# Layer 1's gate and second-norm modulation computed in layer 1's attention instead of layer 0's

### What is the reference?

```python
for l in range(DEPTH):
    need_ctx = l < DEPTH - 1
    sh1, sc1, g1, sh2, sc2, g2 = split(silu(c) @ w_mod[l] + b_mod[l], 6)      # w_mod[l] is 1024 x 6144
    sh1c, sc1c, g1c, sh2c, sc2c, g2c = split(silu(c_ctx) @ w_mod[l] + b_mod[l], 6)
    h_lat = modulate(rmsnorm(x, norm_mix[l]), sh1, sc1)
    h_ctx = modulate(rmsnorm(xc, norm_mix[l]), sh1c, sc1c)
    y_lat, y_ctx = mixer(h_lat, h_ctx, ...)       # input projection, attention A and B, output projections
    x = x + g1 * y_lat
    h_lat = modulate(rmsnorm(x, norm_ffn[l]), sh2, sc2)
    # in layer 0 the same for the context; then the routed experts
    x = x + g2 * grouped_moe(h_lat, ...)
return rmsnorm(x, final_norm)
```

### Which lines change?

`MOD_SETS` gives layer 0 the sets 1, 2, 3 and layer 1 the sets 4, 5 (layer 1's first gates and second norm, and its second gates). Layer 0 computes its twelve chunks in turns 1 to 18, at the same turns as before; layer 1 computes its eight chunks in turns 1 to 8, one each turn. Both layers now load their first gates at the end of attention. The bookkeeping of the slots follows: the expert weights' slots 0, 3, 4 are now weight slots 2, 0, 1.

```diff
+MOD_SETS = (tuple(range(1, MSETS + 1)), tuple(range(MSETS + 1, DEPTH * MSETS)))
...
+        ORDER = [([mod_block(0, c) for c in range(MCHUNKS)] if l == 0 else []) + list(B_IN) + [B_LORA]
+                 + [mod_block(g, c) for g in MOD_SETS[l] for c in range(MCHUNKS)] + list(range(4, BLOCKS))
+                 for l in range(DEPTH)]
...
-        pslot = [w_view(0), wide(z_flat[:, 0:4096]), wide(carve(9216, 4096)), w_view(1), w_view(2),
+        pslot = [w_view(2), wide(z_flat[:, 0:4096]), wide(carve(9216, 4096)), w_view(0), w_view(1),
                  wide(hT[:, :, :].rearrange("p k t -> p (k t)")), wide(carve(13312, 4096))]
-        PSLOT_OF_W = (0, 3, 4)
+        PSLOT_OF_W = (3, 4, 0)
...
-        def set_turn(n):
-
-            return 8 * (n // 5) + (1, 2, 4, 5, 7)[n % 5]
-
-        def set_end(g):
-            return set_turn(MCHUNKS * g - 1) + 1
+        def set_turn(l, n):
+
+            return n + 1 if l else 8 * (n // 5) + (1, 2, 4, 5, 7)[n % 5]
+
+        def set_end(l, g):
+            return set_turn(l, MCHUNKS * (MOD_SETS[l].index(g) + 1) - 1) + 1
...
-                    if l == 0 and done < MCHUNKS * (MSETS * DEPTH - 1) and v == set_turn(done):
-                        modulation(1 + done // MCHUNKS, done % MCHUNKS)
+                    if done < MCHUNKS * len(MOD_SETS[l]) and v == set_turn(l, done):
+                        modulation(MOD_SETS[l][done // MCHUNKS], done % MCHUNKS)
                         done += 1
...
-                    if l == 0:
-                        for g in range(1, MSETS * DEPTH):
-                            if v == set_end(g):
-                                modulated(g)
+                    for g in MOD_SETS[l]:
+                        if v == set_end(l, g):
+                            modulated(g)
...
                 if l:
                     inverse_root(S, NT, 1)
-                    load_gates(l, 0)
...
-                if l == 0:
-                    pool.wait_ge(s_mrow_sp, 64 * (MSETS * DEPTH - 1))
-                    load_gates(0, 0)
+                pool.wait_ge(s_mrow_sp, 64 * MOD_SETS[l][-1])
+                load_gates(l, 0)
                 barrier("pool", pool)
```

More of the change, by code:

```diff
@@ L343, in mod_block, with blocks_in, layer_of, mods_in @@
             return MOD_B + g * MCHUNKS + c
[L345 to L348, removed]
+        ORDER = [([mod_block(0, c) for c in range(MCHUNKS)] if l == 0 else []) + list(B_IN) + [B_LORA]
+                 + [mod_block(g, c) for g in MOD_SETS[l] for c in range(MCHUNKS)] + list(range(4, BLOCKS))
+                 for l in range(DEPTH)]
+        def blocks_in(l, s):
+            return sum(at % 3 == s for at in range(len(ORDER[l])))
         def slot_of(l, b):
             at = ORDER[l].index(b)
-            return at % 3, FIRST[l] + at // 3 + 1
-        def mods_in(s, last):
-            return sum(b >= MOD_B and at % 3 == s for at, b in enumerate(ORDER[0][:last + 1]))
+            return at % 3, (blocks_in(0, at % 3) if l else 0) + at // 3 + 1
+        def layer_of(g):
+            return 0 if g <= MSETS else 1
+        def mods_in(l, s, last):
+            return (sum(b >= MOD_B and at % 3 == s for at, b in enumerate(ORDER[l][:last + 1]))
+                    + (mods_in(0, s, len(ORDER[0])) if l else 0))
         def mod_used(g, c):
-            at = ORDER[0].index(mod_block(g, c))
-            return w_used[at % 3], mods_in(at % 3, at)
+            l = layer_of(g)
+            at = ORDER[l].index(mod_block(g, c))
+            return w_used[at % 3], mods_in(l, at % 3, at)
         def mod_view(s):
@@ L900, in wait_block_used @@
                 if prev >= MOD_B:
-                    sp.wait_ge(w_used[s], mods_in(s, at - 3))
+                    sp.wait_ge(w_used[s], mods_in(l, s, at - 3))
                 elif prev in B_IN:
@@ L917, in _ @@
                     s, n = slot_of(l, b)
-                    if l == 0 and at >= 3 and ORDER[l][at - 3] == mod_block(MSETS * DEPTH - 1, MCHUNKS - 1):
-                        store_modulation(sp, MSETS * DEPTH - 1)
+                    if at >= 3 and ORDER[l][at - 3] == mod_block(MOD_SETS[l][-1], MCHUNKS - 1):
+                        store_modulation(sp, MOD_SETS[l][-1])
                     wait_block_used(l, at)
@@ L923, in _ @@
                         if g and c == MCHUNKS - 1:
-                            if g > 1:
+                            if g > MOD_SETS[l][0]:
                                 store_modulation(sp, g - 1)
@@ L951, in _ @@
                     expert_of = [sp.value_load(ids[0:1, r:r + 1], min_val=0, max_val=E - 1) for r in range(E)]
-                for at, (w, t, half) in enumerate(LOADS[l]):
-                    s, n = expert_load(l, w, t, half)
+                for at, (name, t, half) in enumerate(LOADS[l]):
+                    s, n = expert_load(l, name, t, half)
                     r = unit(l, t)[half]
@@ L959, in _ @@
                     elif l and s in PSLOT_OF_W:
-                        wait_block_used(l, len(ORDER[l]) + PSLOT_OF_W.index(s))
+                        w = PSLOT_OF_W.index(s)
+                        wait_block_used(l, next(n for n in range(len(ORDER[l]), len(ORDER[l]) + 3) if n % 3 == w))
                     elif l and s == SLOTS - 2:
@@ L965, in _ @@
                     if l:
-                        rows = a[w][l, r].rearrange("(p k) n -> p k n", p=P)
+                        rows = a[name][l, r].rearrange("(p k) n -> p k n", p=P)
                     else:
-                        rows = a[w][l].rearrange("e (p k) n -> e p k n", p=P)[bass.ds(expert_of[r], 1)].rearrange(
+                        rows = a[name][l].rearrange("e (p k) n -> e p k n", p=P)[bass.ds(expert_of[r], 1)].rearrange(
                             "e p k n -> p (e k) n")
-                    dst = down_view(pslot[s]) if w == "w_expert_down" else pslot[s]
+                    dst = down_view(pslot[s]) if name == "w_expert_down" else pslot[s]
                     sp.dma_start(dst, rows).then_inc(p_full[s], 16)
@@ L1010, in modulation @@
             def modulation(g, c):
-                s, full = slot_of(0, mod_block(g, c))
+                s, full = slot_of(layer_of(g), mod_block(g, c))
                 pe.wait_ge(w_full[s], 16 * full)
```

### What did one profiled run look like?

The page is one execution under the profiler, slowest core; times in us unless marked ns, Lnnn a source line. Parts: engine busy times, 40 slices in busy tenths (PEclk is TensorE's granted clock), DMA queues, the critical chain, the costliest instruction groups (busy, mean ns, idle before and its releaser), DMA issues. The chain is left out here.

```text
span 1472.7 us, 14465 instructions
## 1 busy us (share of the span) xinstructions
PE 1144.8 (78%) x5687; PEld 686.2 (47%) x5687; DVE 503.5 (34%) x1074; ACT 369.1 (25%) x784; POOL 146.3 (10%) x235
## 2 busy tenths in 40 slices
PE   3399889949997961999898935978798749777881
PEld 0286444538886851443333414745586623233330
DVE  0425654343334345211011036475455431000002
ACT  1233444433223220010001024445444301000001
POOL 2111122210000000010000020212100000000001
PEclk8599999979999955999999976989899869889996
DMA  9522477761311015999999961410146449999992
GB/s 341 174 93 90 190 283 277 302 253 58 115 58 57 0 58 204 427 425 427 426 428 427 407 217 38 150 58 2 57 172 235 193 170 423 428 429 427 427 405 101
DMA packets 58012, 347.95 MB, mean 236 GB/s; under 512 B 4736, under 2 KB 6800, under 8 KB 38480
## 3 DMA queue, kind: packets, MB, share of 16 engines
q1 hardware_dynamic: 46032, 300.39, 50.8%
q0 software_dynamic: 11616, 45.50, 8.1%
q10 hardware_dynamic: 288, 1.05, 0.2%
HBM read 332.66 MB, written 14.25 MB: 236 GB/s over the span
## 5 line engine op out<-in xcount | busy, mean ns | idle before, releaser
L1281 PE MATMUL bank<-wslot,arena 128*64 128x512 f32 (+1 forms) x672 | 267.5, 621 | 26.2 <-DMA hT<-in_w_expert_down 6.0
L991 PE MATMUL bank<-rounded 128*128 128x512 f32 (+2 forms) x560 | 214.3, 383 | 39.3 <-DVE rounded L1594 35.1
L992 PE MATMUL bank<-rounded 128*128 128x512 f32 (+2 forms) x560 | 212.9, 380 | 0.0
L993 PE MATMUL bank<-rounded 128*128 128x512 f32 (+2 forms) x560 | 212.9, 380 | 0.0
L1281 PE MATMUL bank<-arena 128*64 128x512 f32 (+1 forms) x416 | 196.1, 627 | 10.8 <-DMA wslot<-in_w_expert_up 4.5
L1594 DVE TENSOR_TENSOR rounded<-wslot,rounded 128x512 fp32r<-128x512 f32 (+1 forms) x176 | 114.7, 660 | 203.0 <-ACT rounded L1343 203.0
L1343 ACT CAST rounded<-wslot 128x512 fp32r<-128x512 f32 (+1 forms) x176 | 103.8, 595 | 243.5 <-PE bank L993 220.4
L1281 PEld LDWEIGHTS bank<-wslot,arena 128*64 128x64 f32 (+1 forms) x672 | 88.1, 152 | 134.8 <-issue 127.2
L991 PEld LDWEIGHTS bank<-rounded 128*128 128x128 f32 x560 | 108.2, 193 | 61.9 <-POOLq L319 18.3
L992 PEld LDWEIGHTS bank<-rounded 128*128 128x128 f32 x560 | 108.2, 193 | 19.5
L993 PEld LDWEIGHTS bank<-rounded 128*128 128x128 f32 x560 | 107.8, 193 | 19.6
(11 more groups left out here) (226 smaller groups left out, 1222.0 us busy)
## 6 DMA issues: line engine op xcount, KB each, us to landing
wslot<-in_w_mod SPq DMA_DIRECT2D x24, 2048.0 KB, 8.5
wslot<-in_w_expert_gate SPq DMA_DIRECT2D x15, 2048.0 KB, 23.6
wslot<-in_w_expert_down SPq DMA_DIRECT2D x14, 2048.0 KB, 26.4
wslot<-in_w_expert_up SPq DMA_DIRECT2D x13, 2048.0 KB, 24.7
wslot<-in_w_in SPq DMA_DIRECT2D x12, 2048.0 KB, 8.7
arena<-in_w_expert_gate SPq DMA_DIRECT2D x9, 2048.0 KB, 25.9
arena<-in_w_expert_up SPq DMA_DIRECT2D x9, 2048.0 KB, 25.3
arena<-in_w_expert_down SPq DMA_DIRECT2D x8, 2048.0 KB, 25.2
```

What stands on the lines that cost most here:

```text
L991: pe.matmul(dst, hi(k, i), w_hi[:, 0:n], start=k == 0, stop=False)
L992: pe.matmul(dst, lo(k, i), w_hi[:, 0:n], start=False, stop=False)
L993: ins = pe.matmul(dst, hi(k, i), w_lo[:, 0:n], start=False, stop=k == kn - 1)
L1281: ins = pe.matmul(dst[rows, :], lhs[:, k, rows], rhs(w[half][0]), start=first, stop=last)
```

### What were the times without the change?

| what | value |
|---|---|
| median of 3 runs (lowest, highest) | 1471.06 us (1462.34, 1473.37) |
| profiled execution: time, span | 1474.32 us, 1472.7 us |
| busy of the span: PE, DVE, ACT, POOL | 78%, 34%, 25%, 10% |
| mean granted TensorE clock, share of full | 0.883 |
| layer 0, 249.8 to 309.3 us (attention B): PE busy, clock | 55.58 of 59.50 us, 1.00 |
| layer 1, 957 to 1009 us (up to the end of attention A): PE busy, clock | 39.35 of 52.00 us, 0.87 |
| layer 1, 1010 to 1040 us (attention B): PE busy, clock | 29.34 of 30.00 us, 1.00 |
| DMA busy, layer 0, 249.8 to 309.3 us; layer 1, 982 to 1040 us | 0.72; 0.00 |

### What was expected?

PE was taken to bound layer 0's attention B, while layer 1's attention A has idle PE time. Layer 0 gains about 13.6 us, layer 1 loses about 8: net about -6 us, 1465 us, range 1454 to 1475 us.

### Did it help?

Run time went down by 0.68%.

| | before | changed kernel |
|---|---|---|
| median, us (lowest, highest; 13 runs each) | 1472.78 (1462.34, 1477.39) | 1461.25 (1454.64, 1465.84) |
| ratio of changed to before, 95% interval | | 0.9932 (0.9912 to 0.9951) |
| profiled execution: span, mean clock | 1472.7 us, 0.883 | 1462.5 us, 0.890 |
| busy: PE, DVE, ACT, us | 1144.8, 503.5, 369.1 | 1136.7, 503.7, 368.8 |

The changed kernel is faster by 0.68%, about 10 us. The reciprocals of layer 0's pairs 0, 15, 23 and 31 divide its attention into stretches. First the kernel before, pairs 15, 23 and 31 (pair 0 is in the earlier trace rows), then layer 1's last pair (timeline, DVE: start us, duration us).

The account below looks back on a forecast made before the run.

Parts of the forecast that it names:

- four terms: Layer 0's attention gains 12.5 us and, at its end, 1.1 us; layer 1 pays about 7 us and 0.8 us.
- TensorE time freed in layer 0: Layer 0's attention B: eight chunks leave, taking 12.5 us of their 15.4 us of PE off the time.
- The end of layer 0's attention: Before layer 0's barrier: GpSimd's 1.1 us wait for the last set's store goes, the gate load's 8.81 us stays.
- TensorE time added in layer 1: Layer 1's attention: eight chunks are 15.4 us, 8.3 us hidden in PE's idle time, about 7 us paid.
- The forecast's way to no gain: Layer 1: weight transfers and DVE's waits hide nothing; it pays 15.4 + 0.8 us against a gain of 12, giving 1475 us.
- The gate load at the end of layer 1's attention: Layer 1's barrier: gate load and drain (0.81 + 8.81 us) fill GpSimd's 8.83 us idle, standing out by about 0.8 us.
- the weights keep up: Layer 1's attention: DMA is idle there, and layer 1's DMA-bound expert stage simply starts at another time; no cost given.

Follow-up runs that it names:

- two other versions of it: Changed kernel with layer 1's first three weight loads issued in order 2, 0, 1: 1458.53 us; changed kernel with layer 1's chunks spread as in layer 0: 1461.88 us.

### Why the prediction held, and which of its steps failed

The forecast was a gain of 6 us by four terms; the kernel gained about 10 us (ratio 0.9932, 0.9912 to 0.9951), of which the traces assign 8.5 us to the change. The time fell inside the range, but the main cause is not the one that was forecast. The largest part, 7.9 us, is that the barrier at the end of layer 0's attention no longer waits for a 1 MB load to land: without the late chunks the weight slots came free early, and the output weights were issued at 243 us in place of 306.7 us, out of that load's way. Moving the eight chunks of modulation matmuls from layer 0's attention, where TensorE was the bound, to layer 1's, where it had idle time, gave 10.75 us and cost 7.2 us, so 3.6 us net; 3.0 us were lost between the layers.

- **TensorE time freed in layer 0, forecast 12.5 us, measured 10.75 us.** The three chunks beside the pairs of latent tokens gave 3.7 us, 1.2 us each, and the five beside context pairs 7.05 us, 1.4 us each. The forecast took the first three at nearly the full 1.9 us that a chunk holds TensorE, and they gave less. At the end of the stage the changed kernel's trace has TensorE at a mean granted clock of 0.77; in two other versions of it, at 1.00 there, the five gave 8.3 us and the sum was 12.0 us. That the gain comes from the matmuls is shown for a part: with 25 of each set's 32 matmuls left out, TensorE was freed of about 7.0 us in all and the stretch lost 6.1 us. The run with all 20 chunks kept in layer 0 but finished by turn 20 can't add to this: its attention took 146.4 us from first to last reciprocal beside 143.55, with 12.4 us of waits for weights in it.
- **The end of layer 0's attention, forecast 1.1 us, measured 7.9 us. This step failed.** It said that the 8.81 us between the gate load and the end of the barrier stay, since the load stays. It read the wait as a fixed cost of the load. It was the load's landing, 9.0 us after its issue, stretched by 2 MB of output weights issued 1.2 us before it. DVE had ended its work 7.7 us before the next stage could start. In the changed kernel those weights had arrived long before, the load was issued while TensorE still worked and landed in 5.2 us, and the next stage started 0.1 us after DVE's last work. With the load alone put behind the barrier, the kernel before took 1463.6 us beside 1471.82, and the next stage started 7.6 us sooner after GpSimd's last work. By the ratios, 0.9948 beside 0.9932, that one edit gave about three quarters of what the whole change gave.
- **TensorE time added in layer 1, forecast 7 us, measured 7.2 us. The size is luck.** The estimate took what "five chunks" cost in layer 0's attention A, 1.3 us, and charged the rest in full. But only four chunks lie between the two reciprocals that it read, and it set a stretch with a mean granted clock of 0.95 beside one with 0.79. With layer 1's eight chunks spread over attention A and B, four of them between the same two reciprocals cost 2.3 us, and 3.3 us beside versions of the kernel before with a clock of 0.89 there; the three in B cost 2.0 us each. The 7.2 us, too, hold only seven of the eight chunks and a clock of 0.91 beside 0.79; beside the versions with 0.89 they are 8.2 us. Over the whole way from the gather of layer 0's results to the last work of layer 1's attention the cost is 7.4 us. That it is TensorE time is shown for a part: without about half of each chunk's, 4.1 of the 7.2 us went. The forecast's way to no gain, in which chunks in every turn wait for weights and nothing is hidden, did not happen: the chunk matmuls in layer 1 waited for no transfer. Its 1475 us also rests on a gain of 12 us in layer 0, where the forecast's own sum was 13.6.
- **The gate load at the end of layer 1's attention, forecast 0.8 us, measured 0.0.** The last reciprocal and the load behind the barrier are 10.3 us apart in both traces. Nothing large shared the DMA engines with this load; it landed in 5.5 us, 3 us before DVE was done. It is the same misreading as in layer 0.
- **Not forecast: 3.0 us lost between the layers.** Renaming the expert slots made SyncE wait for the release of another slot first, and layer 1's three input weight loads, spread over 23.7 us before, were issued within 6.8 us, just ahead of the store of layer 0's last result. That store landed in 6.8 us in place of 3.7, and the gather waits for it. With the loads in the order of release it was 3.7 us again and the median 1458.53 us beside 1461.25. The forecast said that the weights keep up, and looked only at those that layer 1's attention needs.

By the traces the gain is 2.7 us above the four terms' sum (8.5 us beside 5.8): 6.8 us for the landing and 0.8 us for the gate load of layer 1, less 1.75 us for the matmuls of layer 0, 0.2 us for those of layer 1 and the 3.0 us lost between the layers. The time fell near the forecast also because the landing and the loss between the layers, neither of them in its sum, have opposite signs. The medians are another 1.5 to 3 us apart; that much comes and goes between kernels with the same code in the stretch (419 or 423 us behind layer 1's barrier, 251.8 or 255.6 us before layer 0's first gather). The second goes with the granted clock, 0.88 or 0.86; for the first no cause was found.

### What carries over to other kernels?

Work that fills one engine's idle time is placed by stage: compare two stages of the same shape, one with the work and one without, and charge only the difference. Count which pieces of the work really lie between the two marks, and compare stretches with the same granted clock; here neither was done, and the sum came out near by luck. When you split a gain at a mark, see that the same work stands behind the mark in both kernels. An engine's drain in front of a barrier can be the landing of its last transfer: read the time to landing and what shares the DMA engines, and put a load that nobody needs yet behind the barrier. When buffers are renamed, compare the order in which they are released with the order in which one queue waits for them.

### What did the runs show of the hardware?

- A 1 MB load of a broadcast row from DRAM, issued by GpSimd, landed in 9.0 us when 2 MB of weights had been issued in two loads 0.8 and 1.2 us earlier, in 7.4 us in another kernel with 2 MB issued 2.5 and 3.0 us earlier (and the next load of 2 MB right behind), and in 5.2 and 4.9 us with nothing else in flight. Where a barrier stood behind it and the other engines were done, the next stage started 0.1 to 0.2 us after the landing in all five kernels (9.0, 8.7, 5.3, 5.1 and 4.9 us from issue to landing). The Trainium skill, "DMA: Bandwidth & Descriptors", section "Queues, rings and completion order", says that each DMA engine takes turns between the queues it has work for, packet by packet. These landings agree with it, though none of them shows the turns.
- A 512 KB store landed in 3.7 us when loads of 2048 and 640 KB had been issued in the 9.2 us before it (kernel before), and in 6.8 us when another of 2048 KB was among them.
- The same stretch of code, from layer 0's barrier to its first gather, took 255.5 us at a mean granted TensorE clock of 0.86 in the kernel before, and 251.75 us at 0.88 in the version with a chunk in every turn.
- Four matmuls of 128x32 weights and 512 columns into four 32-partition strips held TensorE 1.00 us at full clock, a single one 0.98 us: leaving three of four out brings nothing.
